# Reordered vector work in the mix stage, a last recurrence chunk overlapped with the output projection, and a final norm on one column per token

## The diff under test

- Mix and output projection of the first layer: VectorE takes the low part of a mixed tile first, then adds squares, then the residual, and only then the low part of the weights. Two residual tiles (4, 5) move from the second half's mix stage to its output projection, which then has two in each of its first two steps.
- Recurrence: ScalarE casts the first four pieces of the output weights (chunks 11 to 14) and the mix tiles of the first half (chunks 11 to 15), GpSimd subtracts the pieces (chunks 12 to 15), VectorE only subtracts the mix tiles. `centre` moves from level 3 to 4, and the four operations of `finish` are spread over levels 1 to 4. In the last step the first projection is issued in two halves between the state's, the solve's and the output's matmuls; the product and the sum that would make a state after the last chunk are left out, as nothing reads it. Transfers of kept tiles are issued in another order.
- Output projections: the second half's centring, variance and bonus come one projection later; four of its mix tiles are cast earlier.
- Final norm: the sum of squares is made as one column per block of 128 tokens, so the root and the reciprocal work on 128x4; four small matmuls spread the result over the partitions into PSUM, and the scaling reads it from there. The scaling of the first half is cut into pairs of tiles.

```diff
-    residual_at = {("wo", 1, 0): (0, "g_post_mix", (6,)), ("wo", 1, 1): (0, "g_post_mix", (7,))}
+    residual_at = {("wo", 1, 0): (0, "g_post_mix", (4, 5)), ("wo", 1, 1): (0, "g_post_mix", (6, 7))}
...
-    for t in range(6):
+    for t in range(4):
         residual_at["mix", 1, 2 * t + 2] = (0, "g_post_mix", (t,))
...
-                pieces.lower_ahead(v, n)
+                late = st in ("mix", "wo") and n > 0
+                if not late:
+                    pieces.lower_ahead(v, n)
+                if s == "ya" and m or (s, m) == ("wo", 0):
+                    low_mix(h, m - 1 if m else 7)
...
-                if here == ("mix", 1, 10):
+                if here == ("wo", 1, 0):
                     v.wait_ge(k.x_in[1], 32)
-                if s == "ya" and m or (s, m) == ("wo", 0):
-                    low_mix(h, m - 1 if m else 7)
                 if here in residual_at:
...
+                        state.fresh += 1
+                        if t < ts[-1]:
+                            v.wait_ge(x_new, state.fresh)
+                if late:
+                    pieces.lower_ahead(v, n)
...
             def total(h):
+                one = k.const("ones")[:, 0:1]
                 pe.wait_ge(acc_ready, 7 * (h + 1))
-                pe.matmul(k.bank(7), k.const("ones"), oacc[h], start=True, stop=False)
+                if h:
+                    pe.wait_ge(root_done, h)
+                for b in range(4):
+                    pe.matmul(k.bank(7)[:, b:b + 1], oacc[h][:, b * P:(b + 1) * P], one, start=b == 0, stop=False,
+                              skip_group_check=True)
                 pe.wait_ge(sq_ready, 8 * (h + 1))
-                pe.matmul(k.bank(7), k.const("ones"), osq[1], start=False, stop=True).then_inc(ss_done, 1)
+                for b in range(4):
+                    last = pe.matmul(k.bank(7)[:, b:b + 1], osq[1][:, b * P:(b + 1) * P], one, start=False, stop=True,
+                                     skip_group_check=True)
+                last.then_inc(ss_done, 1)
+
+            def spread(h):
+                pe.wait_ge(bonus_read, 8)
+                pe.wait_ge(ln_done, 8)
+                pe.wait_ge(rstd_done, rstd_0 + h + 1)
+                for b in range(4):
+                    last = pe.matmul(k.bank(spread_bank[h])[:, b * P:(b + 1) * P],
+                                     rstd[h][:, b:b + 1].to_broadcast((P, P)), ident, start=True, stop=True)
+                last.then_inc(spread_mm, 1)
...
                 if c < C:
                     inv_x(c, 0)
                     turn(c)
+                else:
+                    project(0, (0, 4))
                 if c >= 1:
                     solve(c - 1)
...
                 if c == C:
+                    project(0, (4, KT))
                     y_part(c - 1)
-                    state_product(c - 1)
...
-            pe.wait_ge(y_read, C)
-            pe.wait_ge(s_ready, C)
-            pe.wait_ge(done, 4)
-            for n in range(16):
+            for n in range(1, 16):
                 project(n)
...
+                        if l == 1 and 11 <= c < 15:
+                            pieces.split_ahead(a, 0, most=c - 10)
+                        if (c, l) in cast_at:
+                            split_hi(0, cast_at[c, l])
...
-                        if l == 3 and 8 <= c < 12:
-                            centre(c - 8)
                         if l == 3 and c + 1 < C:
                             masked(c + 1)
-                        if l == 2 and 10 <= c < 14:
-                            finish(c - 10)
+                        if l <= 4 and 10 <= c < 14:
+                            finish(c - 10, (l,))
+                        if l == 4 and 8 <= c < 12:
+                            centre(c - 8)
...
-                        if l == 4 and 10 <= c < 14:
-                            split_first(c - 10)
-                        if l == 2 and c >= 14:
-                            split_first(4 + 2 * (c - 14))
-                        if l == 4 and c >= 14:
-                            split_first(5 + 2 * (c - 14))
-                    if c == 15:
-                        pieces.split_ahead(v, 0)
-                else:
-                    next_state(c - 1)
+                        if (c, l) in first_split:
+                            split_lo(0, first_split[c, l])
...
-            def scale_out(h):
+            def inverse_out(h):
                 v.wait_ge(root_done, h + 1)
+                v.reciprocal(rstd[h], root[h]).then_inc(rstd_done, 1)
+
+            def scale_out(h, ts):
+                v.wait_ge(spread_mm, spread_0 + h + 1)
                 v.wait_ge(sq_ready, 8 * (h + 1))
-                step(v.reciprocal(rstd, root))
...
+                if c >= 12:
+                    pieces.lower(g, c - 11)
```

More of the change, by code:

```diff
@@ L346, in split_tile, with three_passes @@
     return v.tensor_tensor(lo, whole, hi.bitcast(F32), ALU.subtract)
-def three_passes(pe, out, pairs):
+def three_passes(pe, out, pairs, part=(0, 99)):
     for i, ((ah, al), (bh, bl), wait) in enumerate(pairs):
+        if not part[0] <= i < part[1]:
+            continue
         if wait is not None:
@@ L2416, in rwkv_phase @@
     x_back = ((k.x_in[1], 48), (k.x_in[2], 32), (k.x_in[0], 48))
-    osq, oacc, rstd = (view_cp(k, 0), view_cp(k, 512)), (view_cp(k, 1024), view_cp(k, 1536)), view_cp(k, 2048)
-    root = view_cp(k, 2560)
+    osq, oacc = (view_cp(k, 0), view_cp(k, 512)), (view_cp(k, 1024), view_cp(k, 1536))
+    root, rstd = (view_cp(k, 2560, 4), view_cp(k, 2564, 4)), (view_cp(k, 2568, 4), view_cp(k, 2572, 4))
+    (rstd_done, rstd_0), (spread_mm, spread_0) = k.rstd_sems
+    spread_bank = (6, 5)
     def cols(h):
@@ L2427, in cc, with mix_tiles @@
     def cc(i):
-        return KK[:, i % 2, cols(i // 4)]
+        return KK[:, i % 2, cols(0)] if i < 4 else low(3072 + i % 2 * HALF, HALF)
     def sq(i):
-        return KK[:, 2 + i % 2, cols(i // 4)]
+        return KK[:, 2 + i % 2, cols(0)] if i < 4 else low(4096 + i % 2 * HALF, HALF)
+    def mix_tiles(h):
+        return (0, 1, 2, 3, 4, 5, 6, 7) if h else (4, 5, 6, 7, 0, 1, 2, 3)
+    first_split = {(12, 2): 4, (13, 2): 5, (14, 1): 6, (14, 2): 7, (14, 4): 0, (15, 1): 1, (15, 2): 2, (15, 4): 3}
     bonus_v = k.data(21760, HALF)
@@ L2459, in _, with x_again @@
             sp.dma_start(gate[0], part("gate_keep", 0)).then_inc(gate_in[0], 16)
-            for h in range(2):
-                sp.wait_ge(bo_in, 4 * (h + 1))
-                sp.dma_start(k3[:, :, cols(h)], part("mix_keep", h)).then_inc(mix_in[h], 16)
-            sp.wait_ge(y_mm, C)
[L2464 to L2469, removed]
+            kept = io["x_keep"].rearrange("p (t s) -> p t s", t=KT)
+            def x_again(i):
+                ts, h = ((slice(0, 4), 0), (slice(4, 8), 0), (slice(0, 8), 1))[i]
+                sp.dma_start(k.xT[:, ts, cols(h)], kept[:, ts, cols(h)]).then_inc(x_back[i][0], 16)
+            sp.wait_ge(bo_in, 4)
+            sp.dma_start(k3[:, :, cols(0)], part("mix_keep", 0)).then_inc(mix_in[0], 16)
+            sp.wait_ge(done, 4)
+            x_again(0)
+            sp.wait_ge(bo_in, 8)
+            sp.dma_start(k3[:, :, cols(1)], part("mix_keep", 1)).then_inc(mix_in[1], 16)
+            sp.wait_ge(y_mm, C)
+            sp.dma_start(gate[1], part("gate_keep", 1)).then_inc(gate_in[1], 16)
+            x_again(1)
+            load_weights(k, sp, START["wout", 0] + 4)
+            x_again(2)
             load_weights(k, sp, START["end"])
@@ L2488, in mean @@
                     pe.wait_ge(s_ready, 8 + i)
+                if i == 4:
+                    pe.wait_ge(y_read, C)
                 if i:
@@ L2507, in bonus, with project @@
                 block_sum(2, i, r3[:, i % 4, cols(i // 4)]).then_inc(bo_mm, 1)
-            def project(n):
+            def project(n, part=(0, KT)):
                 h, m = plan[n]
-                tiles.may_fill(pe, n)
-                pieces.ready(pe, n)
+                if part[0] == 0:
+                    tiles.may_fill(pe, n)
+                    pieces.ready(pe, n)
+                    if n == 0:
+                        pe.wait_ge(zv_ready, C)
                 p = pieces.of_tile[n][0]
                 pairs = []
-                for i, t in enumerate((4, 5, 6, 7, 0, 1, 2, 3)):
+                for i, t in enumerate(mix_tiles(h)):
                     hi, lo = (hi_r, lo_r) if t >= 4 else (hi_n, lo_n)
@@ L2518, in project @@
                                   (hi[:, t % 4, cols(h)], lo[:, t % 4, cols(h)]), (mix_split, 8 * h + i + 1) if m == 0 else None))
-                three_passes(pe, tiles.bank(n), pairs).then_inc(tiles.filled, 1)
+                last = three_passes(pe, tiles.bank(n), pairs, part)
+                if part[1] == KT:
+                    last.then_inc(tiles.filled, 1)
             def total(h):
+                one = k.const("ones")[:, 0:1]
                 pe.wait_ge(acc_ready, 7 * (h + 1))
-                pe.matmul(k.bank(7), k.const("ones"), oacc[h], start=True, stop=False)
```

(99 more changed lines are left out.)

23 lines of the change are left out of this document (12 added, 11 removed).

## The computation

```python
# first layer
mixed = (gate_attn * y_attn + gate_conv * y_conv) @ w_o[i]
x = x + rms_norm(mixed, g_post_mix[i])
...
# second layer: recurrence over tokens, then a norm per head
mean = jnp.mean(y, axis=-1, keepdims=True)
var = jnp.mean(jnp.square(y - mean), axis=-1, keepdims=True)
y = (y - mean) * lax.rsqrt(var + GN_EPS)
y = y * gn_w.reshape(RWKV_HEADS, HEAD_DIM) + gn_b.reshape(RWKV_HEADS, HEAD_DIM)
y = y + jnp.sum(rh * kh * r_k.reshape(RWKV_HEADS, HEAD_DIM), axis=-1, keepdims=True) * vh
...
o_rwkv = o_rwkv * jax.nn.silu(g_rwkv.astype(jnp.float32))
mix = jnp.concatenate([o_nsa, o_rwkv], axis=-1).astype(x.dtype)
x = x + mix @ w_out
out = rms_norm_2(x, final_g)
```

## The kernel as it stood

| | before |
|---|---|
| device time, median of 3 | 2754.49 us (2752.94 to 2754.62) |
| the profiled execution's own time | 2754.06 us |
| span of the profile | 2752.3 us |
| PE busy | 2632.0 us (96%) |
| PE weight load busy | 2074.7 us (75%) |
| DVE busy | 1433.1 us (52%) |
| ACT busy | 1043.9 us (38%) |
| POOL busy | 401.4 us (15%) |
| mean granted TensorE clock | 0.984 of full speed |

### One profiled run, no edit

One profiled execution on the slowest core, in us unless ns is written; L12 is line 12 of the kernel. 1 busy time (PEld: TensorE's weight loads), 2 busy tenths in 40 slices (PEclk: granted clock), 3 DMA queues, 4 the chain that ended last, 5 costly groups with the idle time before them and its releaser, 6 DMA issues. The chain is left out here.

```text
span 2752.3 us, 43696 instructions
## 1 busy us (share of the span) xinstructions
PE 2632.0 (96%) x18134; PEld 2074.7 (75%) x18134; DVE 1433.1 (52%) x2292; ACT 1043.9 (38%) x1911; POOL 401.4 (15%) x351
## 2 busy tenths in 40 slices
PE   7999999999989999999999998989999999899988
PEld 4887777778778888888888777866776677788766
DVE  6355443435666433464333575265667646556765
ACT  2142223323345433344324544324545545344321
POOL 3311111100000000000000000021112100456544
PEclk9999999999999999999999999999999999999989
DMA  3200111134322222222222123531111243000032
GB/s 146 90 32 31 38 59 66 62 130 152 138 77 92 100 99 92 92 92 92 96 104 107 67 87 138 207 117 48 45 47 47 81 180 107 33 19 19 3 132 98
DMA packets 45940, 238.36 MB, mean 87 GB/s; under 512 B 4272, under 2 KB 4400, under 8 KB 24240
## 3 DMA queue, kind: packets, MB, share of 16 engines
q1 hardware_dynamic: 37968, 209.35, 21.2%
q10 hardware_dynamic: 7776, 26.22, 2.5%
HBM read 205.40 MB, written 30.15 MB: 86 GB/s over the span
## 5 line engine op out<-in xcount | busy, mean ns | idle before, releaser
L355 PE MATMUL ps<-parts,parts 128*128 128x512 f32 (+2 forms) x7896 | 1815.3, 390 | 41.6 <-DVE parts L676 12.9
L355 PEld LDWEIGHTS ps<-parts,parts 128*128 128x128 f32 x7896 | 1453.0, 190 | 396.4 <-issue 35.6
L336 DVE TENSOR_TENSOR parts<-ring,parts 128x1024 fp32r<-128x1024 f32 x240 | 296.4, 1238 | 267.1 <-ACT parts L320 266.9
L320 ACT CAST parts<-ring 128x1024 fp32r<-128x1024 f32 x240 | 249.5, 1043 | 196.8 <-PE ps L355 137.2
L336 POOL TENSOR_TENSOR parts<-ring,parts 128x1024 fp32r<-128x1024 f32 x64 | 159.0, 2491 | 476.6 <-DVE parts L320 476.6
L1882 POOL TENSOR_TENSOR phase_data<-phase_data,stream 128x512 f32<-128x512 f32 x12 | 17.5, 1461 | 1260.2 <-PE ps L1414 1260.2
L714 DVE TENSOR_TENSOR_SCAN stream<-stream 128x513 f32<-128x513 f32 (+3 forms) x96 | 93.6, 975 | 194.9 <-ACT stream L623 194.6
L1118 DVE TENSOR_TENSOR parts<-phase_data,parts 128x512 fp32r<-128x512 f32 (+1 forms) x110 | 76.9, 700 | 183.8 <-ACT parts L1049 169.6
L1600 ACT ACTIVATE stream<-stream,phase_data 128x640 f32<-128x640 f32 (+7 forms) x128 | 93.5, 731 | 84.5 <-DVE phase_data L1806 84.0
L320 DVE CAST parts<-ring 128x1024 fp32r<-128x1024 f32 x64 | 57.3, 905 | 78.1 <-PE ps L355 66.5
L1178 DVE TENSOR_TENSOR phase_data<-phase_data,ps 128x512 f32<-128x512 f32 x48 | 33.0, 687 | 118.9 <-PE ps L355 118.9
(11 more groups left out here) (321 smaller groups left out, 3001.4 us busy)
## 6 DMA issues: line engine op xcount, KB each, us to landing
ring<-in_weights SPq DMA_DIRECT2D x159, 1024.0 KB, 4.8
raw_keep<-phase_scratch SPq DMA_DIRECT2D x21, 256.0 KB, 2.3
normed<-gates_keep ACTq DMA_DIRECT2D x1, 4096.0 KB, 14.1
stream<-in_xT ACTq DMA_DIRECT2D x2, 2048.0 KB, 9.4
x_keep<-stream ACTq DMA_DIRECT2D x1, 4096.0 KB, 13.6
h_keep<-parts SPq DMA_DIRECT2D x1, 4096.0 KB, 17.9
parts<-h_keep SPq DMA_DIRECT2D x1, 4096.0 KB, 13.8
out_T<-stream SPq DMA_DIRECT2D x16, 256.0 KB, 2.1
```

The source lines that it names most:

```text
L320: cast(self.hi(p), self.whole(p)).then_inc(self.k.hi_ready, 1)
L336: g.tensor_tensor(self.lo(p), self.whole(p), self.hi(p).bitcast(F32), ALU.subtract).then_inc(self.k.lo_ready, 1)
L355: last = pe.matmul(out, a, b, start=i == 0 and a is ah and b is bh, stop=i == len(pairs) - 1 and a is al)
```

## Expected

With the matmul engine busy for 96% of the span, only its idle or slow places and the bare ends could yield time: 8 + 13 + 3 = 24 us; predicted 2729 us, range 2721 to 2740.

## On the chip

Change in run time: -1.1%.

| | before | after |
|---|---|---|
| device time, median | 2754.55 us (4 runs, 2752.94 to 2756.30) | 2723.95 us (4 runs, 2720.77 to 2725.97) |
| ratio after / before | | 0.9888, 95% interval 0.9871 to 0.9905 |
| span of the profile | 2752.3 us | 2724.2 us |
| PE / DVE / ACT / POOL busy | 2632.0 / 1433.1 / 1043.9 / 401.4 us | 2627.8 / 1411.6 / 1050.6 / 400.8 us |
| mean granted TensorE clock | 0.984 | 0.988 |

The kernel is 1.1% faster. PE's busy time fell by 4.2 us only, of the 28.1 us by which the span fell: most of what went is idle time of PE, and the clock has a part too, since the mean granted clock rose from 0.984 to 0.988.

The account below looks back on a forecast made before the run.

Parts of the forecast that it names:

- The order of the terms: Across the kernel: the gain at the last chunk is the largest term, 13 us against 8 and 3.
- The mix stage: First layer, second half's mix stage: reordered low parts and two residual pairs moved out win about 9 of 13.1 us.
- a crowded output projection: First layer's output projection: the residuals moved there crowd it, but it has room; costs perhaps 1 us.
- TensorE alone would set most rounds: Second half's mix stage: with every VectorE round shortened, the matmul engine alone sets the pace of most rounds.
- The last chunk: Recurrence's last chunk: spread casts, GpSimd subtractions and half the first projection in the last solve's gaps win about 13 us.
- two waits of 2.2 and 7.3: Last chunk: matmul waits while VectorE casts mix tiles and four weight pieces before combining; both, 2.2 and 7.3 us, go.
- the slow first projection's 2.2: Behind the last chunk: the first projection takes 8.35 us, later ones 6.13; the surplus of 2.2 us goes.
- some 2 us of smaller waits: Last solve: smaller matmul waits, some 2 us, go as half of the first projection fills the gaps.
- The chunks: Chunks taking the casts: casts may cost 1 to 2 us; moved centring and finishing give back about as much.
- The projections were taken as unchanged: Second half's projections: they have the same matmuls as before; no gain or loss was put in the sum.
- The final norm: Kernel's end: 3.35 us reciprocal of 512 columns becomes 4 columns, root and sums shorten, four small matmuls added: 3 us net.
- The way to the other side: Chunks 11 to 15 delayed 3 us each, projections VectorE-bound, residuals stall output projection: 2762 us; slower by over 0.2%: 0.02.

## Looking back

### Why the prediction held, and where its terms were off

**The main cause of the outcome** is that TensorE's waits for VectorE in two places went away, and with them the clock that they had cost. In the first layer's mix stage the order of VectorE's work and two moved tiles give 13.6 us: with that part of the change alone the kernel took 2739.2 us where the kernel before took 2753.7, and the sum behind the stage came 13.6 us earlier. At the last chunk of the recurrence, four weight casts taken from VectorE and given to ScalarE in earlier chunks, the output projection laid over the last chunk's small matmuls, and what goes with them give 15.1 us between the last chunk and the second projection. With the casts and the overlap undone, 9.9 us of it was lost and TensorE waited 7.38 us again. The projections behind it lost 1.8 us and the end of the span gained 1.4.

**The whole.** I forecast 24 us, which gives 2730.5 us; the 2729 us that I wrote (range 2721 to 2740) is 1.5 us lower, for no reason given. The medians give 30.6 us, the two traces 28.1. The sign and the range held, and the range's lower end was only 3 us away. The order of the terms held too, if barely: 15.1 us at the last chunk and 12.8 to 13.6 at the mix stage, where I had 13 and 8.

**The mix stage was mis-sized.** The term was 9 us, less 1 us for a crowded output projection: 8. It measured 12.8 us between the two traces, 13.6 with the part alone (the kernel after comes to the sum ahead of this stage 0.8 us later than the one with the part alone, 714.97 against 714.17 us, so that difference is not the stage's). Of 13.1 us of waits I had counted 9 as won; 10.5 went (2.6 are left). I had left out the clock: behind the 4.42 us wait, 75 matmuls took 19.63 us, and 17.66 with the wait short, 2.0 us. What is left over, 1.1 us of the 13.6, I have not placed. And the output projection, which got two more residual tiles, didn't pay the 1 us: its 75 matmuls run without a gap. I had read what ended the wait (VectorE) and not the granted clock around it, 0.72 from 765 to 777 us. That TensorE alone would set most rounds was right: two rounds keep a wait of 0.6 us each, and one of 1.39 us is left ahead of the output projection. Which of the two edits does it was left unsaid; with the order of the subtractions changed alone the kernel took 2743.4 us, 10.9 us of the 13.6 by the traces, and the moved residual tiles give the other 2.7.

**The last chunk was near, in part by luck.** The term was 13 us: two waits of 2.2 and 7.3, the slow first projection's 2.2, and some 2 us of smaller waits (these add up to 13.7). Measured: 15.1 us to the start of the second projection. The 7.3 us went wholly, the slow projection's 2.2 with it, and so did the smaller waits, 1.9 us (0.86 ahead of the output's matmuls and 1.03 ahead of the first projection). The first of the two large waits did not: 1.39 us of 2.21 stayed, so 0.8 went. VectorE still subtracts a mix tile there (0.68 us), and ahead of it a multiplication that takes 0.42 us in the other chunks takes 1.51, beside work of GpSimd. So the sum counted 1.4 us too much there. It was made good by three things that I had not priced: the small matmuls behind the long wait no longer run at half clock (three groups, 1.2 us together); the product of a last state that nothing reads was dropped (1.07 us, which no run here isolates); and a block sum of the norm moved from before the second projection's start to behind it (0.5 us, which the projections pay back). With the overlap alone undone, two gaps of 0.53 and 0.86 us came back and the kernel took 2726.8 us; with the weight casts alone undone TensorE waited 3.76 us and it took 2730.9; with both undone 2735.0. Here I had counted the clock, from the 8.35 us against 6.13. The kernel before shows it at work: behind the wait of 7.30 us, from 2627.7 to 2633.0 us, the profile records a granted clock of 0.50, the lower of its two levels (1.2 against 2.4 GHz), and 16 small matmuls take 1.12 us instead of 0.68. The Trainium skill, in "TensorE: Matmul & The Clock Gate", section "What's actually happening", has it that activity of the matmul engine releases the full clock and that without it the clock is 1.2 GHz. This trace agrees.

**The chunks: the balance held, its two terms did not show.** I expected 1 to 2 us of cost for the casts and as much back from the moved centring and finishing. From chunk 9 to 15 the kernel before takes 102.3 us, the kernel after 101.7, and the kernel without ScalarE's weight casts and GpSimd's subtractions of them 101.8. So the weight casts cost nothing there, and about 0.6 us came back; the casts of the mix tiles and the moved norm work were not run apart. ScalarE stands idle for 1.4 to 2.4 us ahead of most of its copies in the last chunk's levels, and a weight cast takes 1.04 us.

**The projections were taken as unchanged, and lost 1.8 us.** The 15 projections behind the first take 97.0 us instead of 95.3. 1.0 us of it is the price of the new norm: for the first half's norm the large products now stop twice, 1.54 and 0.65 us, where they stopped once, 1.15 us (from 2674.77 to 2676.31 and from 2682.13 to 2682.78, against 2702.46 to 2703.61). Some 0.5 us is the first block sum of the second half, which used to begin before the second projection and now comes after it; that is no loss, since the stretch before gained it. The rest, 0.2 to 0.3 us, is open.

**The final norm was mis-sized.** The step was that the reciprocal, 3.35 us on the bare path, turns into one of 4 columns, the root and the sums get shorter, and four small matmuls come in: 3 us net. At the end of the span it measured 1.4, and with the 1.0 us that the new form costs in the midst of the projections some 0.4 is left. The reciprocal gave 3.17 us and the root 0.43. The sums gave nothing: what the profile records as 8 matmuls of one column took 1.12 us, against 1.12 for 2 of 512 columns. The spreading took 2.05 us and made VectorE wait 2.23, where the same eight records take 1.05 us in the midst of the projections: at the end the granted clock is down (mean 0.58 from 2711 to 2724 us). With the old norm put back the stretch behind the last addition took 14.7 us, against 13.3; the kernel's time, 2727.6 us (2721.5 to 2728.7), is too uncertain to size it. The Trainium skill, in "TensorE: Matmul & The Clock Gate", section "LDWEIGHTS (loading the stationary operand)", says that a weight load's time goes by the columns of the weights. The trace fits: each of those matmuls of one column has a weight load of 128 columns, and the eight loads are busy for 1.03 of the 1.12 us.

**The way to the other side** did not come. It had ScalarE and GpSimd delay each of five chunks by 3 us, VectorE set the pace of the projections, and the residuals stall the first layer's output projection. The chunks took no longer (101.7 against 102.3 us), and neither projection stage has a wait for VectorE in the trace after, once it has begun.

### What to carry to other kernels

When an in-order engine waits for two results of another engine, let it take them in the order in which they are made: here taking two subtractions in the other order was worth 10.9 us, in a kernel whose matmul engine was busy for 96% of the time. Price a wait of the matmul engine with the matmuls behind it: compare how long the same group takes after the wait and elsewhere, as 19.63 against 17.66 us or 8.35 against 6.13, before you size what its removal brings. And when a long vector operation at the bare end of a kernel is shrunk, count the hand-overs and the matmuls put in for it at the speed that the matmul engine has there after idling (here 2.05 us against 1.05), and count what the new form costs where the old one stood in a busy stretch (here 1.0 us).

### What was not expected of the hardware

- **The same wait doesn't always cost the clock.** In the first layer's last stages both kernels have the same wait of 3.5 us (3.54 before, 3.48 after). The two matmuls behind it took 1.13 us before and 2.08 after, and the mean granted clock from 1500 to 1560 us was 0.97 before and 0.94 after. With the order alone the wait was again 3.48 us, and the two took 1.12 us at a mean clock of 0.97; with the mix part alone the wait was 3.65 us, and they took 1.13 at a mean of 1.00. In one trace each, the three kernels with the second layer of before show 1.12 or 1.13 us, and the kernel after and its four variants 2.07 or 2.08, behind waits of 3.40 to 3.58; what decides between them is open. The 0.95 us of these two matmuls is about the 0.8 us that the kernel after lost between the mix stage and the chunks. It may also be a reason why single executions of one kernel spread over 2 to 7 us (the mean granted clock of the executions of the old-norm kernel was 0.986 in three, at 2727.3 to 2728.7 us, and 0.990 in the one of 2721.5 us). A wait of 2.94 us in the mix stage cost no clock in the one trace that has it, and one of 4.42 us did. At the last chunk the clock fell behind both the 7.30 us of the kernel before and the 7.38 us with casts and overlap undone, but it came back sooner in the second: its first 48 projection matmuls took 12.03 us, against 11.40 at full clock, where the kernel before lost 2.2 us in its first 24.
- **VectorE's casts run two and a half times longer beside GpSimd's subtractions.** A cast of 128x1024 takes 0.69 us alone. Four of them at the last chunk of the kernel before took 6.78 us, 1.7 each, while GpSimd subtracted pieces of the same weights; the longest of them 2.8 us. With the casts put back the same four took 7.25 us. GpSimd's subtraction grew less, from 2.4 us to 2.65. The Trainium skill, in "SBUF — State Buffer", section "Who interferes with whom", names a port pair that the two share, which one of them can hold for a whole instruction while the other waits; that fits casts of up to 2.8 us, a little less than a subtraction of 2.4 us and the cast's own 0.69 together. So the wait of 7.3 us was probably in part made by the engine that had been given the other half of the work. By an estimate from these rows, four casts at 0.69 us instead of 6.78 us would have cut it by some 4 us; no run here has VectorE's casts without GpSimd's subtractions beside them.
